# Compressed-branch exponentials for two heads at a time, row sums on VectorE

## The diff under test

One ScalarE instruction takes the exponentials of two heads, over a view of the PSUM bank with two stretches of ncol columns. It has no accumulator output. VectorE computes the row sums of the four heads of a group with one reduction over `sb`, and waits for it before the reciprocals. The counts that other engines wait for are adapted.

```diff
             elif kind == "c_sum":                      # GpSimd
...
-                e.wait_ge(*k_ex.at((g, grp, 3)))
+                e.wait_ge(*k_ex.at((g, grp, 1)))
...
                 e.tensor_copy(ebf[:, :, 0:ncol], sb[:, :, 0:ncol]).then_inc(*k_bf.up((g, grp)))
...
                                                        # ScalarE, c_exp
-                for rr in range(2):
-                    r = pr * 2 + rr
-                    e.activation(sb[:, r, 0:ncol], bank(6 + pr)[:, rr * 256:rr * 256 + ncol], AF.Exp, scale=SCALE,
-                                 accum_out=lsum[:, grp * 4 + r:grp * 4 + r + 1]).then_inc(*k_ex.up((g, grp, r)))
+                e.activation(sb[:, 2 * pr:2 * pr + 2, 0:ncol], bank(6 + pr).rearrange("p (r k) -> p r k", r=2)[:, :, 0:ncol], AF.Exp,
+                             scale=SCALE).then_inc(*k_ex.up((g, grp, pr)))
...
             elif kind == "c_tr":                       # TensorE
...
-                e.wait_ge(*k_ex.at((g, grp, 3)))
+                e.wait_ge(*k_ex.at((g, grp, 1)))
...
             elif kind == "c_sum":                      # VectorE
...
-                v.wait_ge(*k_ex.at((g, grp, 3)))
+                v.wait_ge(*k_ex.at((g, grp, 1)))
                 cs = slice(grp * 4, grp * 4 + 4)
+                v.tensor_reduce(lsum[:, cs], sb[:, :, 0:ncol], AX.X, ALU.add).then_inc(*v_step.up(("s", g, grp)))
+                v.wait_ge(*v_step.at(("s", g, grp)))
                 v.tensor_scalar(rlc[:, cs], lsum[:, cs], 1e-30, None, ALU.max).then_inc(*v_step.up(("l", g, grp)))
```

## The program it belongs to

```python
s = jnp.einsum('bgrqd,bgcd->bgrqc', qi, kc).astype(jnp.float32) * SCALE
bias = tbl_heads[:, rel_bucket(qpos[:, None] - cmp_end[None, :])].reshape(G, R, Q_BLOCK, nc)
p_cmp = masked_softmax(s + bias, cmp_end[None, :] <= qpos[:, None])
o_cmp = jnp.einsum('bgrqc,bgcd->bgrqd', p_cmp.astype(vc.dtype), vc)
imp = jnp.einsum('bgrqc,cs->bgqs', p_cmp, overlap)
...
_, sel = lax.top_k(imp, n_sel)
```

## Where the time went without the edit

| what | value |
|---|---|
| time, median of 3 runs | 2013.26 us (1991.88 to 2048.06) |
| the profiled execution's own time | 1990.68 us |
| its span on the slowest core | 1989.1 us |
| TensorE matmul busy | 1659.9 us (83%) |
| ScalarE busy | 979.6 us (49%) |
| VectorE busy | 901.1 us (45%) |
| GpSimd busy | 466.0 us (23%) |
| 1100 to 1150 us: TensorE, ScalarE, VectorE, GpSimd busy | 43.22, 46.74, 28.18, 17.43 us of 50 |

### One profiled run, no edit

One profiled execution on the slowest core, in us unless ns is written; L12 is line 12 of the kernel. 1 busy time (PEld: TensorE's weight loads), 2 busy tenths in 40 slices (PEclk: granted clock), 3 DMA queues, 4 the chain that ended last, 5 costly groups with the idle time before them and its releaser, 6 DMA issues.

```text
span 1989.1 us, 41287 instructions; the slowest of 8 cores (1976.8 to 1989.1 us)
## 1 busy us (share of the span) xinstructions
PE 1659.9 (83%) x14656; PEld 925.8 (47%) x14656; DVE 901.1 (45%) x1672; ACT 979.6 (49%) x1542; POOL 466.0 (23%) x456
## 2 busy tenths in 40 slices
PE   6779889746576677787878888799999999999897
PEld 3445555623344445555555555444444444444343
DVE  1333433356766677666665555123234042250322
ACT  3344453124455678888989989524233042130221
POOL 3000001123333444444454345022210000000000
PEclk9989999856567889889988999899999999999998
DMA  9932222963222222111221012511036347256242
GB/s 173 188 96 82 64 89 69 152 84 61 40 40 40 40 41 40 31 29 30 40 34 40 9 34 80 175 45 53 1 96 200 129 149 219 98 151 208 100 156 106
DMA packets 132394, 174.54 MB, mean 88 GB/s; under 512 B 42905, under 2 KB 99489, under 8 KB 131267
## 3 DMA queue, kind: packets, MB, share of 16 engines
q1 hardware_dynamic: 113300, 122.33, 20.5%
q0 software_dynamic: 18896, 49.56, 15.1%
HBM read 191.47 MB, written 46.70 MB: 120 GB/s over the span
## 4 chain that ended last, share of the span: by engine, by line
PE 57%; ACT 16%; DVE 11%; issue 10%; DMA 4%; SPq 1%; DVEq 1%; POOL 1%; ACTq 0%; POOLq 0%
PE pair L944 55%; ACT arena L858 11%; DMA arena<-xf 2%; ACT arena L869 1%; DVE arena L1422 1%; ACT arena L934 1%; DVE arena L1458 1%; ACT arena L940 1%; DVE arena L1412 1%; DVE arena L1403 1%; DMA out<-arena 1%; DVE arena L1492 1%; DMA arena<-ohc 1%; SPq L626 1%; DVE arena L1455 0%
## 5 line engine op out<-in xcount | busy, mean ns | idle before, releaser
L944 PE MATMUL pair<-arena 128*128 128x65 bf16 (+10 forms) x13936 | 1614.7, 278 | 229.0 <-DVE arena L1492 52.3
L944 PEld LDWEIGHTS pair<-arena 128*128 128x128 bf16 (+2 forms) x13936 | 878.2, 102 | 933.9 <-issue 394.4
L858 ACT ACTIVATE arena<-pair 128x1024 bf16<-128x1024 f32 x634 | 616.2, 1030 | 201.1 <-PE pair L944 197.0
L738 POOL TENSOR_TENSOR arena<-arena 128x520 bf16<-128x520 bf16 x136 | 165.0, 1222 | 284.0 <-PE pair L944 272.3
L890 ACT ACTIVATE arena<-pair 128x512 f32<-128x512 f32 x128 | 76.0, 597 | 314.0 <-PE pair L944 311.0
L1403 DVE TENSOR_TENSOR arena<-arena 128x520 bf16<-128x520 bf16 x136 | 134.5, 1014 | 52.9 <-PE pair L944 52.9
L1562 DVE SCALAR_TENSOR_TENSOR arena<-pair,arena 128x512 bf16<-128x512 f32 x128 | 88.0, 690 | 120.7 <-ACT arena L890 120.7
L747 POOL TENSOR_TENSOR arena<-arena 128x512 bf16<-128x512 bf16 x90 | 110.0, 1244 | 25.4 <-ACT arena L858 25.0
L1532 DVE TENSOR_TENSOR arena<-pair,arena 128x512 f32<-128x512 f32 x32 | 20.6, 687 | 199.8 <-PE pair L944 199.8
L768 POOL TENSOR_SCALAR arena<-arena 128x1024 bf16<-128x1024 f32 x16 | 17.9, 1117 | 302.1 <-ACT arena L909 302.1
L1316 DVE TENSOR_TENSOR arena<-pair,arena 128x1024 bf16<-128x1024 bf16 x32 | 39.1, 1224 | 104.1 <-PE pair L953 88.1
(11 more groups left out here) (137 smaller groups left out, 950.4 us busy)
## 6 DMA issues: line engine op xcount, KB each, us to landing
arena<-wf_bf SPq DMA_DIRECT2D x256, 128.0 KB, 3.0
arena<-wf_bf SPq DMA_DIRECT2D x128, 256.0 KB, 3.9
arena<-xf SPq DMA_DIRECT2D x32, 512.0 KB, 4.8
wf_bf<-wf POOLq DMA_DIRECT2D x32, 512.0 KB, 11.4
arena<-xo SPq DMA_DIRECT2D x16, 512.0 KB, 4.8
out<-arena SPq DMA_DIRECT2D x16, 512.0 KB, 2.7
h_own<-arena POOLq DMA_DIRECT2D x8, 512.0 KB, 6.8
q_own<-arena POOLq DMA_DIRECT2D x8, 512.0 KB, 3.1
```

The source lines that it names most:

```text
L738: e.tensor_tensor(VPs[j % 4], VF[:, j, :, :], wv, ALU.mult).then_inc(*e_vpP.up((g, j)))
L858: e.activation(Pts[n % 5], scores(u)[:, :], AF.Exp, scale=SCALE).then_inc(*e_ex.up(u))
L944: return e.matmul(o, lhsT, rhs, start=first, stop=last, skip_group_check=True)
```

## Forecast, written ahead of the run

From about 400 to 1175 us TensorE and ScalarE were taken to alternate on the path. ScalarE's -8 us and VectorE's +5 us gave -3 us; the forecast was 2003 us, a level inside the earlier runs' spread, range 1982 to 2030 us.

## On the chip

New time over old: 1.0046, so close to no change.

| | before | after |
|---|---|---|
| time, median of 10 runs each | 1993.51 us | 2001.86 us |
| ratio of the times, after to before | | 1.0046, 95% interval 1.003 to 1.0063 |
| span of the profiled execution, slowest core | 1989.1 us | 2000.3 us |
| ScalarE busy | 979.6 us | 966.0 us |
| VectorE busy | 901.1 us | 918.3 us |

The kernel became slower by 0.46%, about 9 us.

A forecast was written before the change was run, and what follows sets the result against it.

The forecast's parts named there:

- the sign: Whole kernel: -8 us on ScalarE and +5 us from VectorE, so -3 us, too small to tell from the runs' spread.
- The gain: ScalarE's large exponentials: one instruction for two heads saves 0.21 us a pair, 13 us at most, some 8 on the path.
- The reduction's own time: New row-sum reduction on VectorE, one for each of 32 groups: 0.66 us on average, 21 us in all.
- some 5 us back: VectorE's chain to the transposed copy: row sums 0.42 us earlier, end about 0.25 us later on average, over 0.5 in late groups.
- The feared other side: VectorE's reduction stretched by GpSimd's cast to over a microsecond, paid by all 32 groups: about 2060 us; over 2% slower, chance 0.04.

## Review

### Why the prediction failed on the sign

**The main cause.** The new reduction stands in VectorE's queue between a group's exponentials and the copy of the group's transposed probabilities, ahead of everything that VectorE does next, and it costs the kernel about 15 us; the exponentials of two heads in one instruction give back only 6 us of that. With the new exponentials and the row sums left out the kernel took 0.9969 of the time before (1992 us), with the whole change 1.0046; with the old exponentials and the reduction put in it took 1.0104, and with the new exponentials and a reduction of the same size behind the group's last step 0.9989. The transposes themselves do not wait for the reduction: they were over 4.27 us after a group's first exponential with the change and 4.41 us before, as a mean of all groups and cores, while VectorE came to their copy at 8.38 and not at 7.89 us.

**The number was near by luck.** The forecast of 2003 us lies about 1 us from the measured 2001.86 us, but it was a level inside the spread of three times of the kernel before (1991.88 to 2048.06 us, median 2013.26 us), and that median is 1993.51 us over ten. What the forecast worked out was a change of -3 us; the measured one is +9 us.

**The gain was right.** The forecast counted 0.21 us for each pair of heads, 13 us of ScalarE's time, and some 8 us of it on the path. The trace shows 0.24 us a pair at 223 columns (1.32 us became 0.84 us for four heads), and ScalarE's busy time fell by 13.6 us. With the exponentials in pairs and no row sums, the kernel was about 6 us faster (3 to 9 us by the interval). TensorE's wait for ScalarE fell from 54.4 to 45.5 us as a mean of the cores.

**The reduction's own time was right.** The forecast said 0.66 us on average and 21 us in all; the trace has 0.71 us and 22.8 us.

**The step that failed: "some 5 us back".** The forecast let the exponentials come 0.42 us earlier, took that off the reduction's time, and charged the 0.25 us a group that were left, 8 us over 32 groups, by little more than half. The measured cost of the reduction is 15 us, the difference between the change (1.0046) and the exponentials alone (0.9969). Had nothing been taken off, the forecast's own 21 us, charged by the same share, would have come to some 13 us and its sum to about +5 us. Two things were off in it:

- The earlier exponentials do not arrive at the other end of the chain. With them alone, GpSimd's cast of a group, which waits for them too, started 0.40 us earlier (1.51 and not 1.91 us after the group's first exponential, as a mean of all groups and cores), but VectorE's first step only 0.12 us earlier (1.90 and not 2.02 us), and the copy of the transposes 0.19 us (7.70 and not 7.89 us). VectorE does the group's steps when its own queue comes to them. In the whole change the copy came at 8.38 us, 0.49 us later than before and not 0.25 us.
- The earlier exponentials were used twice: as 8 us less on ScalarE, and as 0.42 us a group taken off the reduction. All that they give, on ScalarE and in the chain together, is the 6 us of the kernel with them alone; the reduction's 15 us come on top in full.

**Only one line was looked at.** The forecast tied the loss to TensorE's wait for the transposed copy. That wait grew by 6.7 us as a mean of the cores (52.6 to 59.3 us), and those for three steps of the main units on VectorE, scaled values, masks and evictions, grew by 7.3, 5.9 and 3.8 us. They stand in the same queue behind the reduction. With the exponentials alone the transposed copy cost 50.2, the scaled values 1.9 and the evictions 16.6 us, with the reduction alone 59.8, 2.8 and 20.7 us, and with both 59.3, 7.5 and 20.9 us, so those rises go with the reduction; the masks were at 17.1 us with the exponentials alone as well, so that rise does not. The Trainium skill, "TensorE: Matmul & The Clock Gate", section "Architectural detail: the array is 16× 32×32, not 1× 128×128", says that VectorE's queue is strictly first in, first out. The traces agree: in the same group of 223 columns the scaled values, which need nothing of the row sums, start 3.23 us after VectorE began on the group with the exponentials alone (1002.37 to 1005.60 us) and 3.78 us after it with the reduction ahead (1012.57 to 1016.35 us).

**Length and place.** A reduction cut to 32 elements in the same place left the kernel at 1.0000 of the time before: about 6 of the 15 us come with one more short step, and about 9 us with the length. How much of the 6 us is the step with its hand-over, and how much the collisions with GpSimd that it shifts, was not tested. A reduction of the full size placed behind the group's last step, where nothing of the group needs it, put the kernel at 0.9989: about 11 of the 15 us go with the place. Some 3 us it costs even there: the mean span of the eight cores was 1979.9 us with the late reduction and 1976.9 us with none, with a standard error of 0.8 us of the difference.

**What stays open.** The reduction cost 15 us on top of the new exponentials and 21 us on top of the old ones. On top of the old ones the two dies were granted a clock of 0.903 and 0.902 in the mean, with the whole change 0.909 both; whether that makes the difference was not tested.

**The feared other side did not happen.** The forecast's way to a slower kernel was a reduction stretched by GpSimd's cast to over a microsecond in all groups. At 508 elements it took 682 ns, as long as a reduction of 512 elements elsewhere (675 ns before), though the cast starts beside it. The stretch moved to other instructions: the 4-column step behind it went from 315 to 585 ns in the mean, the first weighted sum from 670 to 370 ns, 955 ns together after 985 ns before. The kernel became slower for another reason, work put into an in-order queue ahead of steps that TensorE waits for.

### What to carry to other kernels

Moving work from one engine to another is two changes: count what the first engine gives, with nothing taken off, and count apart what the second engine's queue loses, from the instruction's place to every wait behind it. An engine that is busy 45% of the span still holds up the busiest one, if the new work is put into its queue ahead of a step that the busiest one waits for, even where that step needs nothing of the new work. Time gained at the head of a chain reaches its end only as far as the next engine is free to take it up, so read from the trace what the next engine does at that moment.

### What the runs showed of the hardware

An instruction of 4 columns on VectorE (line 1443) took 0.17 us when it started ahead of GpSimd's cast, and 0.86 and 0.99 us when it came while GpSimd ran a product; a reduction beside GpSimd's cast kept its 1.03 ns an element (1.08 us for 892 elements). The Trainium skill, "SBUF — State Buffer", section "Who interferes with whom", says that a reduction on this chip never contends with GpSimd, while a `tensor_scalar` can wait for GpSimd's whole instruction; the trace agrees with both, by those numbers.

On ScalarE the read of the row sum is an instruction of its own: its record is 0.21 us long, but it costs 0.09 us from start to start, since neighbours overlap. ScalarE's busy time fell by 13.6 us (979.6 to 966.0 us), while the 128 dropped records of some 0.21 us alone sum to 27 us. An engine's busy time counts a stretch in which two records overlap once (before, ScalarE's records sum to 1071.6 us and its busy time is 979.6 us), whereas the groups by line are plain sums. So the engine's busy time and the time from start to start gave the size that the forecast needed, and the sum of the records did not.
